# A seven-product block scheme for the gate and up tiles of groups two and three in two gated feed-forwards

## The edit

In groups two and three a gate tile and an up tile are taken together. The two output halves (gate, up), the two halves of the 1024 inputs and the two halves of the 512 tokens make a 2 x 2 by 2 x 2 block product, for which seven products of half-size blocks are formed: each is 4 x 3 matmuls of 256 columns. Three sums of token halves are made once per feed-forward, with the norm's scale and gain folded in (`token_sums_made`, during the down tiles of group one); four sums of weight blocks are made for each pair on DVE, and all seven weight factors are split by ACT and DVE into eight half places of the weight ring. Products are accumulated in PSUM on top of one another; ACT copies an accumulator to another bank where two results start from the same sum, the fifth product is added by DVE, and SiLU and gating work on token halves. The clearing of `kv` moves to the last group. Group one, and the down projections, stay as they were.

```diff
+        LEFT, RIGHT = HALVES
+        t12_hi, t12_lo = kv[:, 0:4, :], kv[:, 4:8, :]
+        t3_hi, t3_lo = (kv[:, b:b + 2, :].rearrange("p a (b c) -> p (a b) c", b=2) for b in (8, 10))
+        def token_sums(k):
+            b = 8 + 4 * (k % 2)
+            return tuple(z[:, b + i, :] for i in range(4))
+        def token_factor(i):
+            return ((h_hi, h_lo, 0, LEFT), (t12_hi, t12_lo, 0, LEFT), (t12_hi, t12_lo, 0, RIGHT), (h_hi, h_lo, 4, LEFT),
+                    (t3_hi, t3_lo, 0, LEFT), (h_hi, h_lo, 4, RIGHT), (h_hi, h_lo, 0, RIGHT))[i]
+        def part_place(group, q, i):
+            return (7 * q + i + (2 if group == 2 else 0)) % (2 * R)
+        def weight_part(group, q, c, i):
+            h = part_place(group, q, i)
+            slot, half = (c - 2 * q + h // 2) % R, h % 2
+            cols = slice(half * SEQ, (half + 1) * SEQ)
+            return w_hi[:, slot, cols], w_lo[:, slot, cols]
+        def raw_blocks(c):
+            a, b = raw[:, c % R, :], raw[:, (c + 1) % R, :]
+            return a[:, 0:SEQ], a[:, SEQ:], b[:, 0:SEQ], b[:, SEQ:]
+        w_sum, fifth, corrected = scr[:, 2, :], scr[:, 3, LEFT], scr[:, 3, RIGHT]
+        def pair_banks(q, c):
+            one, two = ring[:, c % R, LEFT], ring[:, (c + 1) % R, :]
+            return one, bank[q % 2][:, LEFT], two[:, LEFT], bank[2 + q % 2][:, LEFT], two[:, RIGHT]
...
-                for u in range(4, FFN_TILES):
+                for u in range(4, 24):
                     c = first + u
-                    pos, n = (u % 24, 8) if u < 48 else (u - 48, 6)
-                    if u > 6:
+                    if 6 < u < 21:
                         split(c)
-                    if pos >= 2 * n or pos % 2:
-                        continue
-
-                    act.wait_ge(post, c + 1 + R)
-                    g = scr[:, pos // 2 % 2, :]
-                    nc.scalar.activation(g, g, ACT.Silu).then_inc(evac, 1)
+                    if 17 <= u < 21:
+                        sums_upper(layer, u - 17)
+                    if u < 16 and u % 2 == 0:
+                        act.wait_ge(post, c + 1 + R)
+                        g = scr[:, u // 2 % 2, :]
+                        nc.scalar.activation(g, g, ACT.Silu).then_inc(evac, 1)
+                for group in (1, 2):
+                    c0, n = first + 24 * group, FFN_GROUPS[group][1]
+                    pairs_upper(layer, group, c0, n)
+                    for u in range(24 * group + 2 * n, 24 * group + 2 * n + KB):
+                        if group == 2 or u < 45:
+                            split(first + u)
...
+            def pairs_upper(layer, group, c0, n):
+                def part(q, i):
+                    c, p = c0 + 2 * q, pair_number(layer, group, q)
+                    a11, a12, s3, a22 = raw_blocks(c)
+                    if i in (1, 2, 4, 5):
+                        act.wait_ge(s_w_sum, 4 * p + {1: 1, 2: 3, 4: 2, 5: 4}[i])
+                    elif i == 0:
+                        act.wait_ge(*loaded_tile(c))
+                    elif i == 6:
+                        act.wait_ge(*loaded_tile(c + 1))
+                    if q == 0:
+                        act.wait_ge(tile_done, c0 - 3 + part_place(group, 0, i) // 2 + R)
+                    elif i == 0:
+                        act.wait_ge(tile_done, c - 2 + R)
+                    else:
+                        act.wait_ge(s_prod7, 6 * (p - 1) + i)
+                    src = (a11, w_sum, w_sum, a12, s3, a12, a22)[i]
+                    ins = nc.scalar.activation(weight_part(group, q, c, i)[0], src, ACT.Copy)
+                    if i == 6:
+                        ins.then_inc(w_hi_ready, 2)
+                    else:
+                        ins.then_inc(s_part_hi, 1)
+                def parts(q, *which):
+                    if q < n:
+                        for i in which:
+                            part(q, i)
+                cw = c0 + 2 * n
+                parts(0, 0, 1, 2, 3, 4)
+                for q in range(n + 1):
+                    c, p = c0 + 2 * q, pair_number(layer, group, q)
+                    one, five, y_bank, z_bank, w_bank = pair_banks(q, c)
+                    if q == 0:
+                        parts(0, 5, 6)
+                    parts(q + 1, 0)
+                    if q:
+                        act.wait_ge(s_pair_added, 3 * p)
+                        nc.scalar.activation(y_hi[:, q - 1, :], scr[:, (q - 1) % 2, :], ACT.Copy).then_inc(s_pair_read, 1)
+                    if q == n:
+                        break
+                    g = scr[:, q % 2, :]
+                    act.wait_ge(s_prod7, 6 * p + 1)
+                    nc.scalar.activation(y_bank, one, ACT.Copy).then_inc(s_pair_read, 1)
+                    parts(q + 1, 1)
+                    act.wait_ge(s_prod7, 6 * p + 2)
+                    nc.scalar.activation(fifth, five, ACT.Copy).then_inc(s_pair_read, 1)
+                    parts(q + 1, 2)
+                    act.wait_ge(s_prod7, 6 * p + 3)
+                    nc.scalar.activation(z_bank, one, ACT.Copy).then_inc(s_pair_read, 1)
+                    parts(q + 1, 3)
+                    act.wait_ge(s_prod7, 6 * p + 4)
+                    nc.scalar.activation(g[:, LEFT], y_bank, ACT.Silu).then_inc(s_pair_read, 1)
+                    parts(q + 1, 4)
+                    act.wait_ge(s_prod7, 6 * p + 5)
+                    nc.scalar.activation(w_bank, one, ACT.Copy).then_inc(s_pair_read, 1)
+                    if q == n - 1 and group == 1:
+                        split(cw - LEAD)
+                    parts(q + 1, 5)
+                    act.wait_ge(s_pair_added, 3 * p + 2)
+                    nc.scalar.activation(g[:, RIGHT], g[:, RIGHT], ACT.Silu).then_inc(s_pair_read, 1)
+                    parts(q + 1, 6)
+                    if q == n - 1:
+                        if group == 2:
+                            split(cw - LEAD)
+                            act.wait_ge(tile_done, cw + R)
+                        split(cw + 1 - LEAD)
+                        split(cw + 2 - LEAD)
...
+            def pair(layer, group, q, c):
+                p = pair_number(layer, group, q)
+                one, five, y_bank, z_bank, w_bank = pair_banks(q, c)
+                target = (one, five, one, y_bank, one, z_bank, w_bank)
+                def products(i):
+                    part_hi, part_lo = weight_part(group, q, c, i)
+                    hi, lo, k0, cols = token_factor(i)
+                    for k in range(4):
+                        s = slice(k * P, (k + 1) * P)
+                        m = onto_seed(target[i], part_hi[:, s], part_lo[:, s], hi[:, k0 + k, cols], lo[:, k0 + k, cols],
+                                      i < 2 and k == 0, k == 3)
+                    if i < 6:
+                        m.then_inc(s_prod7, 1)
+                    else:
+                        m.then_inc(tile_done, 2)
+                pe.wait_ge(post, c + 2)
+                pe.wait_ge(s_part_lo, 6 * p + 2)
+                products(0)
+                products(1)
+                pe.wait_ge(s_pair_read, 7 * p + 1)
+                pe.wait_ge(s_part_lo, 6 * p + 4)
+                products(2)
+                products(3)
+                pe.wait_ge(s_pair_read, 7 * p + 3)
+                pe.wait_ge(s_part_lo, 6 * p + 6)
+                products(4)
+                products(5)
+                pe.wait_ge(s_pair_read, 7 * p + 5)
+                pe.wait_ge(w_ready, c + 2)
+                products(6)
             def ffn(layer, first):
                 four_abreast(first)
                 for u in range(4, FFN_TILES):
                     c = first + u
                     pos, n = (u % 24, 8) if u < 48 else (u - 48, 6)
+                    if u >= 24 and pos < 2 * n:
+                        if u == 24:
+                            for b in (2, 3):
+                                nc.tensor.matmul(bank[b][:, :], ones_r[:, :], y_hi[:, 0, :], start=True, stop=True)
+                            pe.wait_ge(s_comb, 20 * (layer + 1))
+                        if pos % 2 == 0:
+                            pair(layer, u // 24, pos // 2, c)
+                        continue
...
+                    before_pairs = u in (22, 23, 24, 46, 47, 48)
+                    if u > 7 and not before_pairs:
                         lower_w(c)
-                    if u == FFN_TILES - 1:
+                    if 18 <= u < 22:
+                        token_sums_made(layer, u - 18, first, lambda k: v(f"pre_ffn{layer}", k))
+                    elif u == 22:
+                        token_sum_lower(layer, 3)
+                    if before_pairs:
+                        first_parts(layer, 1 + u // 25, first + (24 if u < 25 else 48), (u - 1) % 24 - 21)
...
+            def token_sums_made(layer, k, first, gain_of):
+                if k == 0:
+                    done(first + 15)
+                if k >= 2:
+                    dve.wait_ge(s_comb, 20 * layer + (6, 11)[k - 2])
+                t4, ts, t12, t3 = token_sums(k)
```

(181 more changed lines are left out.)

## The program it belongs to

```python
def _rmsnorm(x, g):
    xf = x.astype(jnp.float32)
    y = xf * lax.rsqrt(jnp.mean(xf * xf, axis=-1, keepdims=True) + EPS)
    return (y * g.astype(jnp.float32)).astype(x.dtype)

def _swiglu(xn, w_gate, w_up, w_down):        # 1024 -> 2816 -> 1024
    g = jnp.einsum('bsd,df->bsf', xn, w_gate)
    up = jnp.einsum('bsd,df->bsf', xn, w_up)
    return jnp.einsum('bsf,fd->bsd', jax.nn.silu(g) * up, w_down)
...
        h = _swiglu(_rmsnorm(x, pre_ffn_g[layer]), ffn_w_gate[layer], ffn_w_up[layer], ffn_w_down[layer])
        x = x + _rmsnorm(h, post_ffn_g[layer])
```

## Baseline

| | us |
|---|---|
| time before, median of 3 runs | 3094.79 (3094.71 to 3094.96) |
| span of the profiled execution | 3091.6 |
| PE busy in it | 3051.5 (99%) |
| DVE busy in it | 2063.6 (67%) |
| ACT busy in it | 1217.6 (39%) |

### Its profile

The page is one execution under the profiler, slowest core; times in us unless marked ns, Lnnn a source line. Parts: engine busy times, 40 slices in busy tenths (PEclk is TensorE's granted clock), DMA queues, the critical chain, the costliest instruction groups (busy, mean ns, idle before and its releaser), DMA issues.

```text
span 3091.6 us, 42698 instructions
## 1 busy us (share of the span) xinstructions
PE 3051.5 (99%) x16266; PEld 2585.9 (84%) x16266; DVE 2063.6 (67%) x2947; ACT 1217.6 (39%) x1782; POOL 0.2 (0%) x4
## 2 busy tenths in 40 slices
PE   9999999999999999999999999999999999999998
PEld 7889998888888888888888888868888878788886
DVE  6978886664788777676575556776454686664546
ACT  5764445553322224554332222544222276542221
POOL 0000000000000000000000000000000000000000
PEclk9999999999999999999999999999999999999999
DMA  7765542212354553211232232432332356222222
GB/s 288 247 212 174 183 156 96 69 62 75 105 168 150 191 184 114 84 55 55 89 103 95 87 104 96 116 128 84 97 101 96 103 86 78 77 89 96 96 96 75
DMA packets 103077, 359.88 MB, mean 116 GB/s; under 512 B 12152, under 2 KB 15360, under 8 KB 102912
## 3 DMA queue, kind: packets, MB, share of 16 engines
q1 hardware_dynamic: 101216, 354.41, 34.9%
q10 hardware_dynamic: 1696, 3.16, 2.1%
HBM read 349.14 MB, written 2.10 MB: 114 GB/s over the span
## 4 chain that ended last, share of the span: by engine, by line
PE 87%; DVE 7%; ACT 3%; issue 2%; DMA 1%; DVEq 0%; SPq 0%; ACTq 0%
PE ring L1844 26%; PE ring L1845 25%; PE ring L1846 25%; DVE w_lo L2875 2%; PE bank L2303 1%; DMA raw<-ws 1%; PE bank L1844 1%; PE bank L1845 1%; PE bank L1846 1%; ACT w_hi L997 1%; PE bank L2329 1%; PE bank L2324 1%; PE ring L2290 1%; PE ring L2291 1%; PE bank L2505 1%
## 5 line engine op out<-in xcount | busy, mean ns | idle before, releaser
L1844 PE MATMUL ring<-h_hi,w_hi 128*128 128x512 f32 (+1 forms) x2749 | 1003.1, 365 | 9.0 <-DVE w_lo L2875 1.9
L1845 PE MATMUL ring<-h_lo,w_hi 128*128 128x512 f32 (+1 forms) x2749 | 994.6, 362 | 0.0
L1846 PE MATMUL ring<-h_hi,w_lo 128*128 128x512 f32 (+1 forms) x2749 | 994.3, 362 | 0.0
L2875 DVE TENSOR_TENSOR w_lo<-raw,w_hi 128x1024 fp32r<-128x1024 f32 x590 | 720.4, 1224 | 267.9 <-ACT w_hi L997 254.2
L997 ACT ACTIVATE w_hi<-raw 128x1024 fp32r<-128x1024 f32 x590 | 622.4, 1056 | 663.1 <-PE ring L1846 632.9
L1844 PEld LDWEIGHTS ring<-h_hi,w_hi 128*128 128x128 f32 x2749 | 519.0, 189 | 94.7 <-DVE w_lo L2875 5.7
L1846 PEld LDWEIGHTS ring<-h_hi,w_lo 128*128 128x128 f32 x2749 | 518.7, 189 | 80.6
L1845 PEld LDWEIGHTS ring<-h_lo,w_hi 128*128 128x128 f32 x2749 | 519.3, 189 | 75.1
L1844 PE MATMUL ring<-y_hi,w_hi 128*128 128x512 f32 (+1 forms) x1448 | 533.3, 368 | 3.8 <-DVE y_lo L4056 1.5
L1846 PE MATMUL ring<-y_hi,w_lo 128*128 128x512 f32 (+1 forms) x1448 | 530.7, 367 | 0.0
L1845 PE MATMUL ring<-y_lo,w_hi 128*128 128x512 f32 (+1 forms) x1448 | 530.6, 366 | 0.0
(11 more groups left out here) (423 smaller groups left out, 3053.6 us busy)
## 6 DMA issues: line engine op xcount, KB each, us to landing
raw<-ws SPq DMA_DIRECT2D x593, 512.0 KB, 3.4
z<-ws SPq DMA_DIRECT2D x56, 512.0 KB, 4.4
x<-ws SPq DMA_DIRECT2D x8, 512.0 KB, 9.9
x<-x_t SPq DMA_DIRECT2D x1, 2048.0 KB, 11.9
out_t<-x SPq DMA_DIRECT2D x8, 256.0 KB, 2.0
z<-xc ACTq DMA_DIRECT2D x6, 256.0 KB, 11.3
xc<-ctx_t SPq DMA_DIRECT2D x1, 1024.0 KB, 7.1
z<-ropes ACTq DMA_DIRECT2D x2, 512.0 KB, 4.6
```

Of the source, the lines that this page charges most:

```text
L1844: nc.tensor.matmul(o, a_hi, b_hi, start=start, stop=False)
L1845: nc.tensor.matmul(o, a_hi, b_lo, start=False, stop=False)
L1846: return nc.tensor.matmul(o, a_lo, b_hi, start=False, stop=stop)
L2875: nc.vector.tensor_tensor(w_lo[:, u, :], raw[:, u, :], f(w_hi[:, u, :]), ALU.subtract).then_inc(w_ready, 1)
```

## Forecast, written ahead of the run

PE alone bounds the kernel before, DVE the changed pairs: +27 us in steady pairs, -3 us for last pairs, +4 us at group ends, at most some us before group two, in all about +27 us; 3122 us, 8 in 10 between 3098 and 3142.

## Measured

Run time stayed within half a per cent, up by 0.15%.

| | before | after |
|---|---|---|
| median | 3094.75 us (3092.44 to 3097.32, 20 runs) | 3098.93 us (3096.78 to 3103.03, 20 runs) |
| span of the profiled execution | 3091.6 us | 3097.5 us |
| PE busy | 3051.5 us | 3043.0 us |
| DVE busy | 2063.6 us | 2198.0 us |
| ACT busy | 1217.6 us | 1336.2 us |

The ratio is 1.0015 with a 95% interval of 1.0009 to 1.0022: slower by about 4 us, where +27 us was forecast.

What follows compares the result with a forecast made beforehand.

Steps and rivals of the forecast that it cites:

- A half-width matmul costs more than half, so an eighth fewer products save only 0.80 us per pair: PE in groups two and three: 10.08 us per pair instead of 10.88, at most 22 us saved over 28 pairs.
- DVE's loop, not PE, sets the steady pair: Steady pairs: DVE's operations and waits set about 12.0 us per pair, and PE waits for accumulator copies made after DVE's sums.
- the wait of DVE for a half SiLU and a weight part on ACT: After the fifth product's second addition, DVE waits for ACT's half SiLU and copy of part six, estimated 0.42 and 0.63 us.
- A steady pair takes 12.0 us: Steady pairs of groups two and three: 1.1 us more per pair in 24 or so intervals, +27 us.
- sixteen operations were counted at their full durations: DVE per pair: twelve operations at 0.692 us and four at 0.425, 10.0 us, some 10.6 with about 0.04 us between them.
- its waits of 1.05 and 0.3 us: DVE idle per pair: 0.42 and 0.63 us for ACT's half SiLU and part six, about 0.3 us before part three.
- the sums of token halves crowd DVE before group two: Before group two: sums of token halves add DVE work, costing at most some us.
- The ends of the groups cost 1 us each, for a first down tile split late: Each group's end: weight tiles of the first down tiles are split late, about +1 us each, +4 us.
- The rival in the prediction: DVE's operations overlap the waits better and PE keeps its pace: about 3080 us; faster by over 0.2% was given 0.12.

## Afterwards

### Why the prediction was wrong: the direction held, the size did not

**The main cause of the outcome.** The scheme does save PE time, 0.80 us for each of 28 pairs of a gate and an up tile (84 half-width matmuls at 0.120 us instead of 48 at 0.227 us), 22.4 us in all. PE then waits about as much as it saved: gaps between its matmuls that were not there before come to 25.9 us, and two filler matmuls per feed-forward to 0.9 us. The kernel became 4.2 us slower (ratio 1.0015, interval 1.0009 to 1.0022), where about 27 us were forecast. Of the gaps, by the distances between matmul starts,

- about 9.3 us lie in the first pairs of the four groups (two in each feed-forward), where ACT's copy of an accumulator stands behind a weight part that waits for DVE (1.9 to 2.1 us each, and in group two 0.3 us for another copy), and 1.5 us in a stretch of lower TensorE clock behind one of these waits;
- about 8.6 us lie at the ends of the groups: in each feed-forward 1.3 us in group two and 0.8 us in group three, where lower parts of down tiles come on DVE ahead of the last hidden block, and 1.9 us in group three, where ACT splits the first down tile late, and some 0.1 us behind each;
- the rest, about 6.5 us, lies in the steady pairs, which took 10.37 us instead of PE's 10.08 us.

That these are waits of order, and not the price of the scheme's products, was shown: with two of ACT's operations moved ahead of those that wait for DVE, the kernel took 3085.56 us (0.9967 of before, 0.9953 to 0.9981), and with the group ends rearranged too 3078.93 us (0.9950, 0.9934 to 0.9967). With DVE's sums and lower parts cut to 64 of 512 columns and ACT's order unchanged it took 3083.0 us (0.9955, 0.9939 to 0.9972), so what ACT's operations waited for was DVE's work.

**A half-width matmul costs more than half, so an eighth fewer products save only 0.80 us per pair: right.** The pair ran at 10.08 us wherever PE was left alone.

**DVE's loop, not PE, sets the steady pair: right.** The prediction named the wait of DVE for a half SiLU and a weight part on ACT, 1.05 us by its estimate; the trace has 1.08 us. When ACT made that part ahead of the SiLU, the pair fell from 10.37 to 10.08 us. ACT's order is part of the same loop: with only the accumulator copy moved ahead of a weight part that waits for DVE, the pair fell to 10.15 us.

**A steady pair takes 12.0 us: wrong, and this is the step that failed.** The term of the sum that was mis-sized is DVE's work: sixteen operations were counted at their full durations (0.692 and 0.425 us) plus 0.04 us, 10.6 us. A spacing of 0.73 us is what DVE's operations have, in both kernels, where one waits for the end of the one before it. Independent operations follow at 0.60 and 0.33 us, although each still shows a duration of 0.69 or 0.42 us. Twelve times 0.60 and four times 0.33 is 8.5 us, 2.1 us less. Put into the forecast's own sum, with its waits of 1.05 and 0.3 us, that gives 9.9 us, just under PE's 10.08 us: DVE's loop and PE's work are nearly equal, and small waits that the sum left out brought the loop to 10.37 us. So the steady pair got faster by 0.51 us instead of slower by 1.1 us; over the 24 or so steady intervals -12 us instead of +27 us. The Trainium skill, Vector Engine (DVE) Microarchitecture Reference, section 5.2, "Measured stream behaviour on trn2", gives 1.0417 ns per column plus about 75 ns per instruction after overlap: an estimate from it is 0.61 us for 512 columns and 0.34 us for 256. The trace agrees, with 0.60 and 0.33 us.

**The starts of the groups: not in the sum.** The prediction named only that the sums of token halves crowd DVE before group two, "at most some us"; there PE's matmuls show no gap at all. What it left out is the first pair of each group, which cost about 9.3 us and the clock's 1.5 us. The prediction laid out a steady pair, but not the first, where DVE begins the next pair's sums only 3.7 to 3.9 us after PE has begun, because three lower parts of the first pair are still to be made.

**The ends of the groups cost 1 us each, for a first down tile split late: too little.** They cost 1.4 us in group two and 2.9 us in group three, 8.6 us in all. The late split is there in group three (1.9 us); the rest is PE's wait for the lower part of the last hidden block.

The last three errors partly cancel: a steady state that was 39 us too dear, and edges that were about 16 us too cheap. That the kernel came out slower, as forecast, is luck in part: the steady pairs, which were to make it slower, made it faster, and the edges outweighed them. The measured 3098.93 us lies at the lower end of the forecast's 3098 to 3142 us, and only because these errors offset each other. The rival in the prediction, 3080 us if PE keeps its own pace, is near what the kernels with reordered work took (3085.56 and 3078.93 us).

### What to carry to other kernels

When a busy engine is to be the next bound, read the distance between starts of independent operations in a dense stretch, not durations, and not the spacing of a chain in which each step needs the last. Here the trace of the kernel before had both, 0.61 and 0.71 us for 512 columns, next to each other. Where an in-order engine serves two others, put what the bounding engine waits for ahead of what itself has to wait; and lay out the first and the last turn of a loop as carefully as the middle, for here they held two thirds of the loss. Where two operations hold the same engine one after the other, fixing one can only move the wait. Moving the accumulator copy alone left the kernel 1.1 us under the kernel before, moving the last weight part alone 0.1 us over it, and both together 9.8 us under it. The first pairs gained almost nothing from either alone, and over 5 of their 9.3 us from both. Compare each such step with the kernel that it edits (here 4.2 us over), not only with the one before.

### What the runs showed of the hardware that was not expected

After a gap of 2.1 us in the first pair of group three, PE's matmuls of 256 columns followed at 0.21 us instead of 0.12 us, for some 3.6 us. The windows of the changed kernel (window, its length, busy us of PE, PEld, DVE, ACT and POOL with the instruction counts, granted clock, DMA share, GB/s):

```profile
2367.40:2369.40 2.00, 0.09 (x1) 0.00 (x0) 1.27 (x3) 0.89 (x3) 0.00 (x0) 1.00 0.89 352
2369.40:2373.00 3.60, 3.54 (x17) 3.54 (x18) 2.80 (x5) 2.09 (x6) 0.00 (x0) 0.54 0.02 6
...
2989.00:2992.00 3.00, 3.00 (x28) 3.00 (x27) 2.97 (x6) 1.60 (x4) 0.00 (x0) 1.00 0.02 5
```

A granted clock of 0.54 means that PE ran at the lower of its two levels, 1.2 instead of 2.4 GHz, nearly throughout. An equal gap in the second feed-forward (the last window follows it) was not followed by it. In the kernel in which ACT only made the last weight part ahead of the SiLU it was the other way round: the granted clock stayed at 1.00 behind the gap in the first feed-forward, and fell in the second, to 0.80 and 0.71 in two adjoining windows. There it fell a second time behind the gap of 1.9 us at the end of group three (0.66 over 5.0 us), and so it did in the kernel with DVE's work cut to 64 columns (0.64 over 4.7 us). In all, of 18 gaps of 1.9 to 2.1 us in the traces of these kernels, four were followed by the lower clock. Each cost about 1.5 us of slower matmuls (16 at 0.21 instead of 0.12 us in the first), in the changed kernel 0.9 us net, 13.4 us of distances against 12.5 us in the other feed-forward, because DVE catches up meanwhile and later waits are shorter. So a gap of 2 us can cost another 1 to 1.5 us, and whether it does differs from one place or execution to the next. The Trainium skill, TensorE: Matmul & The Clock Gate, "What's actually happening", tells of the start of a kernel that how many matmuls run at the lower clock varies from run to run; these traces show a like variation behind equal gaps in mid-kernel, of which that sentence does not speak. The runs of the changed kernel spread over 6.3 us (3096.8 to 3103.0 us, 20 runs) and those with only the last weight part moved over 7.3 us (3090.7 to 3098.0 us, 10 runs), but two sets of 20 runs of the kernel before spread over 4.9 and 6.1 us too. In the seven traces group two of the first feed-forward begins between 2229.7 and 2234.0 us, so executions differ by over 4 us before the pairs begin; that the clock makes this spread was not tried.
